# Weights fetched four slots at a time, each transfer issued when what lies four slots ahead has landed

## What was changed

Four slots make one DMA (4 MB, 32 KB per partition), and the ring has 16 slots. The last ten slots come in DMAs of 2, 2, 2, 1, 1, 1 and 1 slots. Every DMA, not only those of the tail, waits for the landing of the last DMA that ends at least four slots before its own first slot, besides the wait for `slot_done`. Room in SBUF comes from a scratch buffer that is shared (`a_tmp` lies in `g_tmp`) and a smaller scratch for descriptors.

```diff
-RING = 14
-GROUP = 2
-TAIL = (1,) * 12
-IN_FLIGHT = 3
+RING = 16
+GROUP = 4
+TAIL = (2, 2, 2, 1, 1, 1, 1)
+REMAIN = 4
+SCRATCH = 512
...
-        mixers = sb("mixers", [P, 7552])
+        mixers = sb("mixers", [P, 7040])
...
-        a_tmp = part(BW)[OWN]
...
+        a_tmp = g_tmp[:, 1, :]
...
                 if s + n > RING:
 
                     sp.wait_ge(slot_done, s + n - RING)
-                if g >= len(groups) - len(TAIL):
-
-                    first, _, value = groups[g - IN_FLIGHT]
+                ended = [before for before in groups[:g] if before[0] + before[1] <= s - REMAIN]
+                if ended:
+
+                    first, _, value = ended[-1]
                     sp.wait_ge(landed[first % RING], value)
...
-    nc = bacc.Bacc("TRN2", target_bir_lowering=False, num_devices=CORES)
+    nc = bacc.Bacc("TRN2", target_bir_lowering=False, num_devices=CORES,
+                   dynamic_dma_scratch_size=SCRATCH)
```

## What the kernel has to compute

```python
h = rms_norm(x, norm_mix_pre)                 # x: 512 x 2048
za, zb, zc, zd = split(h @ w_in)
y_a = gmlp_mixer(za, ...) @ a_w_out           # y_b attention, y_c pooling, y_d convolution
merged = sum(sigmoid(h @ w_gate[i] + b_gate[i]) * y[i] for i in range(4))   # w_gate[i]: 2048 x 2048
x = x + rms_norm(merged @ w_o, norm_mix_post)
h2 = rms_norm(x, norm_ffn_pre)
gu = h2 @ w_ffn_in                            # 2048 x 11264
f = (silu(gu[..., :5632]) * gu[..., 5632:]) @ w_ffn_out
return x + rms_norm(f, norm_ffn_post)
```

## Where the time went without the edit

| what | value |
|---|---|
| time, median of 2 runs | 796.97 us (796.26 to 797.68) |
| the profiled execution's own time | 794.88 us |
| its span, slowest core | 793.1 us |
| spans of the 8 cores | 789.8 to 793.1 us |
| PE busy | 602.9 us, 76% |
| DVE, ACT busy | 127.8 us, 88.2 us |
| main DMA queue | 263.73 MB, 97.6% of the 16 engines' span |
| HBM read | 264.72 MB, 334 GB/s over the span |

### Profiler output for the unedited kernel

The page is one execution under the profiler, slowest core; times in us unless marked ns, Lnnn a source line. Parts: engine busy times, 40 slices in busy tenths (PEclk is TensorE's granted clock), DMA queues, the critical chain, the costliest instruction groups (busy, mean ns, idle before and its releaser), DMA issues.

```text
span 793.0 us, 6116 instructions; the slowest of 8 cores (789.8 to 793.1 us)
## 1 busy us (share of the span) xinstructions
PE 602.9 (76%) x2633; PEld 240.7 (30%) x2633; DVE 127.8 (16%) x295; ACT 88.2 (11%) x158; POOL 3.2 (0%) x9
## 2 busy tenths in 40 slices
PE   3999999988678767676887757657777766666767
PEld 2463443323122212222233232313322232323224
DVE  3009340040040021004611000010101010000011
ACT  2001123120010011012121000010101010000021
POOL 1000000000000000000000000000000000000000
PEclk9888888889998999998779998999888899989998
DMA  9999999999999999999999999999999999999897
GB/s 279 337 345 343 339 348 342 336 340 347 345 338 345 344 337 340 341 336 339 336 345 340 338 341 346 337 345 339 347 339 343 337 342 334 343 343 340 291 329 225
DMA packets 20088, 265.65 MB, mean 335 GB/s; under 512 B 2239, under 2 KB 2239, under 8 KB 3165
## 3 DMA queue, kind: packets, MB, share of 16 engines
q1 hardware_dynamic: 19728, 263.73, 97.6%
q10 hardware_dynamic: 333, 1.53, 0.8%
HBM read 264.72 MB, written 0.52 MB: 334 GB/s over the span
## 4 chain that ended last, share of the span: by engine, by line
DMA 66%; PE 29%; DVE 3%; ACT 1%; issue 0%; DVEq 0%; SPq 0%; ACTq 0%
DMA ring<-weights 65%; PE psum L757 12%; PE psum L735 9%; PE psum L960 2%; PE psum L744 2%; DMA x<-x_window 1%; PE psum L751 1%; DVE stats L504 1%; PE psum L912 0%; PE psum L770 0%; DVE ht_region L656 0%; ACT mixers L336 0%; DVE x L660 0%; PE psum L792 0%; PE psum L927 0%
## 5 line engine op out<-in xcount | busy, mean ns | idle before, releaser
L757 PE MATMUL psum<-ring,cmap_region 128*64 128x512 f32 x704 | 181.8, 667 | 73.2 <-DMA ring<-weights 71.0
L757 PE MATMUL psum<-ring,ht_region 128*64 128x512 f32 x576 | 162.8, 680 | 36.6 <-DMA ring<-weights 36.6
L960 PE MATMUL psum<-ring,mixers 128*64 128x256 f32 x704 | 87.6, 405 | 38.4 <-DMA ring<-weights 25.8
L757 PEld LDWEIGHTS psum<-ring,cmap_region 128*64 128x64 f32 x704 | 55.8, 153 | 193.9 <-issue 131.3
L757 PEld LDWEIGHTS psum<-ring,ht_region 128*64 128x64 f32 x576 | 51.5, 151 | 132.9 <-issue 78.3
L336 ACT ACTIVATE mixers<-psum 64x512 f32<-64x512 f32 (+3 forms) x66 | 34.6, 527 | 417.0 <-PE psum L757 343.6
L735 PE MATMUL psum<-ring,ht_region 128*128 128x512 f32 (+1 forms) x160 | 75.2, 640 | 0.8 <-DVE ht_region L537 0.8
L960 PEld LDWEIGHTS psum<-ring,mixers 128*64 128x64 f32 x704 | 54.0, 145 | 69.2 <-ACT mixers L336 21.3
L735 PEld LDWEIGHTS psum<-ring,ht_region 128*128 128x128 f32 x160 | 34.9, 220 | 40.0 <-issue 37.1
L688 DVE TENSOR_TENSOR mixers<-psum,mixers 64x512 f32<-64x512 f32 x11 | 7.5, 682 | 237.1 <-ACT mixers L336 237.1
L624 DVE TENSOR_TENSOR g_sum<-psum,g_tmp 64x512 f32<-64x512 f32 x16 | 10.9, 682 | 204.9 <-ACT g_tmp L336 204.9
(11 more groups left out here) (118 smaller groups left out, 178.8 us busy)
## 6 DMA issues: line engine op xcount, KB each, us to landing
ring<-weights SPq DMA_DIRECT2D x119, 2048.0 KB, 38.1
ring<-weights SPq DMA_DIRECT2D x11, 1024.0 KB, 9.7
x<-x_window SPq DMA_DIRECT2D x1, 1024.0 KB, 8.1
cmap_region<-pool_map ACTq DMA_DIRECT2D x1, 1024.0 KB, 15.8
ring<-weights SPq DMA_DIRECT2D x4, 256.0 KB, 7.6
out<-h_tok SPq DMA_DIRECT2D x2, 256.0 KB, 2.1
vecs<-vectors ACTq DMA_DIRECT2D x1, 410.0 KB, 8.3
rows<-spread_rows ACTq DMA_DIRECT2D x1, 60.0 KB, 9.7
```

The costliest lines, as they stand in the source:

```text
L757: last_mm = mm(psum[half, bank, :], lhs[:, k, OWN], slot[:, i * NW:i * NW + NW], start=k == 1 or (k == 0 and bias_row is None), stop=k >= ...
L960: last_mm = mm(psum[half, c, 0:HW], f_t[:, j % 2, i, :], slot[:, at:at + HW], start=j == 0 and i == 0, stop=j == FC - 1 and i == SLOT_KT - 1)
```

## Measured

Run time went up by 0.86%.

The changed kernel takes 804.9 us (median of 11 runs, 802.06 to 806.62) against 797.06 us before (10 runs): a ratio of 1.0086, 95% interval 1.0069 to 1.0104. It is slower by 0.9%; the medians lie 7.8 us apart. The forecast was 793.5 us, within 782 to 803. A ratio compares only runs in which neither half of the cores lags the other by over 1%.

A forecast was written before the change was run, and what follows sets the result against it. The prediction took weight transfers by DMA to bound the kernel nearly everywhere, at an unchanged rate. With start and end unchanged and 3 us regained in the tail, 797 - 3 = 794 us; it predicted 793.5 us, range 782 to 803.

The forecast's parts named there:

- I see no higher rate: Whole weight stream: rows of 32 KB for 16 KB leave the rate at 340 to 342 GB/s; all 264 MB still fetched.
- The way to slower that was named: Every issue waits for all sixteen engines, whose skew costs idle time throughout: 28 us, 825 us; slower by over 2%, chance 0.07.
- The start stays: Kernel start: x goes first and the first product begins at 17 us, with four slots as one transfer or two.
- 3 us back in the tail: Tail: 4 MB left queued instead of about 2 MB regains 3 us of 3.3 us of idle DMA engines.
- About 25 us to a landing, two transfers deep: DMA queue: a transfer lands about 25 us after issue, two deep, where 2 MB took 38.0 us, six deep.
- The end stays: Kernel end: 4.45 us of last products, then 2 us of scaling, remain as before.

## Afterwards

### Why the prediction was wrong

**The main cause.** The kernel is bound by the stream of weights, and one DMA for four slots, whose rows lie back to back in HBM at a pitch of 32 KB, lowers the rate of that stream: to 334, 338 and 338 GB/s in the stretches 40 to 200, 200 to 400 and 400 to 600 us, from 341, 342 and 342 before, with the DMA engines busy throughout in both. In the two profiled runs that is 7.3 us. In the tail 1.8 us were gained, and some 3 us were lost after 780 us, so that the cores ended 9.0 us later on average; the medians of all runs lie 7.8 us apart. With each such transfer cut into two DMAs, of the first and of the second half of every row, and nothing else undone, the rate was 341, 344 and 342 GB/s and the kernel took 0.994 of the time before (794.8 us). With the transfers left whole and the rows moved to a pitch of 36 KB it was 339, 341 and 340 GB/s, and 1.002.

**What it is not.** It is not the length of a packet: with packets of 16 KB in the same DMAs of 4 MB the rates stayed at 334 and 339 GB/s from 40 to 400 us, and the time at 1.005. It is not the wait for landings: with the queue as deep as before the rates were 336 and 339 GB/s. It is not the size of a DMA alone, as the wider pitch shows. What is left is where in HBM the addresses lie that a transfer reads together. The wider pitch changed only that, and the rate came back; it did so on a second chip too, there without the wait. Two more variants changed which addresses are read together, and the time moved with both, but they are no clean test: the halves also made the DMAs smaller, and 1.019, with each partition's bytes taken from two places 2 MB apart, rests on two runs of 807.3 and 818.9 us. Which addresses get in each other's way, and why the first 600 us suffer more than the rest, no run shows. The Trainium skill, "DMA: Bandwidth & Descriptors", section "Latency and other measured facts", tells of copies slowed by row pitches of 512 KiB and more, large powers of two, and of 4 KB of padding that restored full rate; the direction agrees here (334 to 339 GB/s in the first long stretch), at a far smaller pitch and a far smaller loss.

**Step by step.**

- "I see no higher rate": row length was said not to hold the rate, because the tail's single slots, in rows of 8 KB, ran at 345 GB/s beside 341 GB/s for rows of 16 KB. The length of a row is indeed not the cause, as rows of 32 KB at the wider pitch show. What failed is the step from there to an unchanged rate. Two sizes that run alike say nothing of a third that lies otherwise in memory; 341 GB/s was taken as fixed, and the new transfers ran at 334 to 338 GB/s, a term of 7.3 us that the sum has at nothing. The way to slower that was named was another one, and the upper end of the range, 803 us, lies 1.9 us under the result.
- "The start stays": the first product was to begin at 17 us. In the slowest core it began at 24.7 us, after 8.15 us of waiting for four slots that land as one. This cost nothing that shows at the end: 12.2 MB had moved by 40 us in both kernels, and TensorE catches up and waits for weights again.
- "3 us back in the tail": the mechanism was right, the size off. The idle engines were read from core 1, where the share from 740 to 760 us was 0.86; the mean of the eight cores was 0.93. Their mean rate there rose from 315.5 to 337.4 GB/s, and from 325.3 to 334.9 in the 20 us after: 20 x 21.9/341 + 20 x 9.6/341 = 1.8 us of bytes. No run puts the old tail back alone.
- "About 25 us to a landing, two transfers deep": 24.9 us, as forecast.
- "The end stays": 4.45 us of last products behind the last weights were to remain, then 2 us of scaling (it took 3.0 us, before and after). This step failed too. It held in two cores (3.69 us of products); in four, 12.3 to 14.0 us of products followed the last landing that TensorE waited for, and in two more TensorE was never held up after 763.0 and 764.6 us for weights. The slowest core is one of these: its granted clock was 0.81, and its last four slots took 8.43 us, for 6.92 us in a core at 1.00. With 4 MB queued and two slots to a DMA the last pieces come later after their issue (a single slot 14.7 to 15.9 us, before 9.3 to 10.0), so that more products are left at the end; that this is the reason for the some 3 us is argued, not tested. With two slots to a DMA throughout, where the rate was back, all eight cores ended in this way and the mean core took 2.2 us more than before.
- The way to slower that was named, that waiting for all sixteen engines at every issue costs idle time throughout, to 825 us, is not what happened: the share of the engines stayed at 1.00. A small part of the wait is possible but not shown: without it the ratio to the kernel before was 1.004 in place of 1.009, but the two were not timed side by side, and with rows 36 KB apart it made no difference (1.0019 with it, 1.0015 without).

### What to carry to other kernels

When a stream from HBM sets the time, a rate measured for one shape of transfer isn't a constant of the chip: larger DMAs can be slower, with the engines just as busy, so look at the rate of each stretch and not only at the busy share. Change the size of a DMA and the place of its rows in memory one at a time, and try a few KB of padding, or two DMAs by halves of every row, before giving up on larger transfers. Look also at what ends the chain in every core: a tail that keeps the engines busy can still leave more work behind the last landing. Read a loss from all cores and not from the slowest alone before counting on getting it back.

### What the runs showed of the hardware

- The busy share of the DMA engines is blind to this loss: 1.00 at 341 GB/s before and at 333 to 336 GB/s after, from 40 to 200 us, in every core. The same bytes just keep them busy for longer.
- In some runs two neighbouring cores lag together. With two slots to a DMA and the wait, one run had cores 4 and 5 at 802.9 and 805.3 us and the other six at 791.5 to 796.6; with partitions fed from two places 2 MB apart, a run had 796.9 and 795.5, 804.7 and 805.2, 792.1 and 795.2, 805.5 and 803.9 us for cores 0 to 7. The Trainium skill, "HBM Reference", section "Specifications (TRN2)", says that the two cores of a pair share the bandwidth of one HBM domain; these spans agree with it, but no run shows that this sharing makes a pair late.
- A queue with 4 MB left in it at each issue kept the engines as busy as a deep one: with rows 36 KB apart their share was 1.00 in both from 40 to 720 us, a transfer landed 24.7 us after its issue with the wait and 40.3 us without, and the times were 1.0019 and 1.0015 of the kernel before.
